# The experts' sums move into the experts' program, and TensorE takes the odd tiles

## The chip, the core and the metric

The kernel runs on one core of a Trainium2 chip. The core has a matrix engine (TensorE, PE in the profile; its weight loads are PEld), a vector engine (VectorE, DVE), an activation engine (ScalarE, ACT), a general engine (GpSimd, POOL) and SyncE (SP), which here only issues DMAs. Sixteen DMA engines move data between HBM and the on-chip memory SBUF. Products land in a second on-chip memory, PSUM. The metric is the device time of one execution in microseconds, lower is better.

## The reference, cut to what matters

A decoder layer: a state-space mixer gives h, then a mixture of experts adds to it, then a last RMSNorm. Each of the 2048 tokens goes to two experts, and its two result rows are added to h with two gates. The end, which is what the change touches, is:

```
xr = xt[row_token].reshape(n_blk, ROW_BLOCK, d)
yr = lax.map(expert_block, (xr, blk_e)).reshape(cap, d)      # blocks of 128 rows, one expert each
out = jnp.zeros((n, d), f32).at[row_token].add(yr.astype(f32) * row_gate[:, None])
h = h + out
return rmsnorm(h, ln_final)
```

with d = 1024 and rmsnorm(x, g) = x * rsqrt(mean(x * x) + 1e-6) * g.

## The kernel before, in words

The kernel is three programs one after the other, each with one instruction stream for every engine. At the end of a program all engines meet: each drains its own work, and none goes on before the last has come.

`build_mixer` computes h and the gates and leaves h in HBM (`h_d`), with the expert inputs (`hn_d`) and the tables that say which rows belong to which block. `build_experts` walks over the blocks of 128 rows, 46 in this data and 64 at most. For a block GpSimd gathers its rows, TensorE multiplies (three products each, of a high and a low part), and GpSimd scatters the 128 result rows to `y_d` in HBM, at row 2048 r + t for the r-th expert of token t. Every engine runs a loop of 32 passes with two blocks each; passes behind the last block are empty but are still run through. In the same program SP loads the 16 tiles of h (128 tokens of 1024 numbers, 0.52 MB each) into SBUF, at line 1540: the first six (`HP`) when all weights have been split, the others when the last block's first product is done, since they lie where its weights stood.

`build_combine` is the third program. For each of 16 tiles SP loads the two rows sets of y (line 1919) into one of 12 pairs of buffers (`ya`), and VectorE adds them to the h tile with two instructions that multiply by a gate and add (line 1962):

```
for r in range(2):
    nc.vector.scalar_tensor_tensor(out=h, in0=ya[i % Y][r][:, :], scalar=gates[:, i, r:r + 1], in1=h,
                                   op0=ALU.mult, op1=ALU.add).then_inc(s_sum, 1)
```

ScalarE squares the sum and adds up each row (line 1948), GpSimd turns that into 1/rms with two instructions (lines 1932 and 1934, one number in each partition), VectorE scales the tile by it and by the gain vector `gB` (line 1971), and ScalarE issues the store (line 1942). VectorE's order is: sums of tile i + 1, then the scaling of tile i. The gain vector is loaded by ScalarE at the program's start (line 1938). Semaphores carry the order: `s_ya` (rows_loaded) for y, `s_h` for h, `s_sum` (sums), `s_sq` (final_squares), `s_rs` (final_rstd), `s_o` (out_ready), `s_od` (out_stored).

Of the kernel before, what the change touches and what calls it, by code (L numbers as in the profile page):

```python
# [5 lines left out]
F32 = mybir.dt.float32  # L6
# [3 lines left out]
ALU = mybir.AluOpType  # L10
ACT = mybir.ActivationFunctionType
AX = mybir.AxisListType

P = 128
D = 1024
S = 2048
# [3 lines left out]
TAU = 8  # L20
PR = G // 2
DC = D // P
NT = S // P
# [1356 lines left out]
AT = {}  # L1380
# [10 lines left out]
HP = 6  # L1391
# [56 lines left out]
def build_experts(nc, weights, hn_d, h_d, y_d, ident, rows, blk, region):  # L1448

# [9 lines left out]
    with ctx:  # L1459
# [50 lines left out]
        s_yV = sem("y_copied_dve")  # L1510
        s_ys = [sem(f"y_stored{j}") for j in range(2)]

        block = ctx.enter_context(nc.Block())
        word = lambda eng, j, hi: eng.value_load(blk[0:1, bass.ds(j, 1)], min_val=0, max_val=hi)
        ended = lambda w: w // 16
# [7 lines left out]
        @block.sync  # L1523
        def _(sp):


            with sp.Fori(0, NE - 1) as i:
                e = word(sp, i + (NBT + 2), NE - 1)
                for j in range(NPC):
                    sp.wait_ge(s_pL, NPC * i + (NPC + j + 1 - RAW))  # L1530
                    region.load_piece(sp, weights, e, j, i + 1)


            assert D * (NT - HP) <= 3 * 2 * PC and (NPC * NE) % RING == 0
            last = last_block(sp)
            sp.wait_ge(s_pL, NPC * NE)
            for i in range(NT):
                if i == HP:
                    sp.wait_ge(s_1, last + 1)
                sp.dma_start(h_tile(region, i), tile_rows(h_d, i // TAU, i % TAU)).then_inc(region.s_h[i], 16)  # L1540

        @block.gpsimd
        def _(pool):
# [40 lines left out]
            pool.wait_ge(s_ys[1], 16 * ((last + 1) // 2))  # L1584
            pool.wait_ge(s_xg[0], 16 * ((last + 4) // 2))
            pool.wait_ge(s_xg[1], 16 * ((last + 3) // 2))

        @block.scalar
        def _(act):
# [82 lines left out]
            with act.Fori(0, NB // 2) as i:  # L1672
                for j in range(2):
                    x = 2 * i + j
                    with act.If(x < last + 1):
                        with act.If(x < last):
                            step(x + 1, 1 - j, False)
                            act.nop()
                        with act.Else():
                            hidden_high(x)  # L1680
                            copy_y(x, j)
                            act.nop()
                        act.nop()

        @block.vector
        def _(dve):
# [85 lines left out]
            with dve.Fori(0, NB // 2) as i:  # L1772
                for j in range(2):
                    x = 2 * i + j
                    with dve.If(x < last + 1):
# [6 lines left out]
                            dve.nop()  # L1782
                        dve.nop()

        @block.tensor
        def _(pe):
            def transpose_rows(x, j, half):
# [89 lines left out]
                            pe.nop()  # L1877
                        pe.nop()


def build_combine(nc, ln_final, h_d, y_d, out, gates, region):

    Y = 12
    ctx = ExitStack()
    with ctx:  # L1885
        def sb(name, shape, dt=F32):
            return ctx.enter_context(nc.sbuf_tensor(name, shape, dt))

        def sem(name):
            return ctx.enter_context(nc.semaphore(name))  # L1890

        ht = [h_tile(region, i) for i in range(NT)]
        at = D * (NT - HP)
        tiles = [region.arena[:, at + D * j:at + D * j + D] for j in range(2 * Y + 2)]
        assert at + D * len(tiles) <= AT["R7"][0]
        ya = [tiles[2 * j:2 * j + 2] for j in range(Y)]
        sq, gB = tiles[2 * Y:]
        st = sb("st", [P, 2 * NT])
        mh = sb("mh", [P, 1])
        s_h = region.s_h  # L1900
        s_ya = [sem(f"rows_loaded{j}") for j in range(Y)]
        s_g = sem("final_gain_loaded")
        s_mh = sem("minus_half")
        s_sum = sem("sums")
        s_sq = sem("final_squares")
        s_rs = sem("final_rstd")
        s_o = sem("out_ready")
        s_od = sem("out_stored")
        block = ctx.enter_context(nc.Block())

        @block.sync
        def _(sp):
            def load(i):

                if i >= Y:
                    sp.wait_ge(s_sum, 2 * (i - Y) + 2)
                for r in range(2):
                    src = y_d[S * r:S * r + S]
                    sp.dma_start(ya[i % Y][r][:, :], tile_rows(src, i // TAU, i % TAU)).then_inc(s_ya[i % Y], 16)  # L1919

            for i in range(NT):
                load(i)
            sp.wait_ge(s_od, 16 * NT)

        @block.gpsimd
        def _(pool):
            nc.gpsimd.memset(mh[:, :], -0.5).then_inc(s_mh, 1)
            pool.wait_ge(s_mh, 1)

            for i in range(NT):  # L1930
                pool.wait_ge(s_sq, i + 1)  # L1931
                nc.gpsimd.tensor_scalar(st[:, NT + i:NT + i + 1], st[:, i:i + 1], 1.0 / D, EPS, ALU.mult, ALU.add).then_inc(s_rs, 1)  # L1932
                pool.wait_ge(s_rs, 2 * i + 1)
                nc.gpsimd.tensor_tensor(out=st[:, NT + i:NT + i + 1], in0=st[:, NT + i:NT + i + 1], in1=mh[:, 0:1], op=ALU.pow).then_inc(s_rs, 1)  # L1934

        @block.scalar
        def _(act):
            act.dma_start(gB[:, :], ln_final.partition_broadcast(P)).then_inc(s_g, 16)

            def store(i):  # L1940
                act.wait_ge(s_o, i + 1)
                act.dma_start(tile_rows(out, i // TAU, i % TAU), ht[i]).then_inc(s_od, 16)

            for i in range(NT):
                act.wait_ge(s_sum, 2 * i + 2)
                if i > 0:
                    act.wait_ge(s_sq, i)
                nc.scalar.activation(sq[:, :], ht[i][:, :], ACT.Square, accum_out=st[:, i:i + 1]).then_inc(s_sq, 1)  # L1948
                if i >= 1:
                    store(i - 1)  # L1950
            store(NT - 1)

        @block.vector
        def _(dve):
            dve.wait_ge(s_g, 16)

            def add(i):
                h = ht[i][:, :]
                dve.wait_ge(s_h[i], 16)
                dve.wait_ge(s_ya[i % Y], 32 * (i // Y + 1))  # L1960
                for r in range(2):
                    nc.vector.scalar_tensor_tensor(out=h, in0=ya[i % Y][r][:, :], scalar=gates[:, i, r:r + 1], in1=h,  # L1962
                                                   op0=ALU.mult, op1=ALU.add).then_inc(s_sum, 1)
                    dve.wait_ge(s_sum, 2 * i + r + 1)

            add(0)
            for i in range(NT):
                if i + 1 < NT:
                    add(i + 1)
                dve.wait_ge(s_rs, 2 * i + 2)  # L1970
                nc.vector.scalar_tensor_tensor(out=ht[i][:, :], in0=ht[i][:, :], scalar=st[:, NT + i:NT + i + 1],  # L1971
                                               in1=gB[:, :], op0=ALU.mult, op1=ALU.mult).then_inc(s_o, 1)


def build(nc, a, out):
    W_d = nc.dram_tensor("W_d", [8 * P, 1024], F32).ap()
    T_d = nc.dram_tensor("T_d", [P, 8 * 1024], F32).ap()
    G_d = nc.dram_tensor("G_d", [2 * P, 8 * 512], F32).ap()
    h_d = nc.dram_tensor("h_d", [S, D], F32).ap()
    hn_d = nc.dram_tensor("hn_d", [S, D], F32).ap()  # L1980
    y_d = nc.dram_tensor("y_d", [2 * S + P * NBT, D], F32).ap()
    with ExitStack() as ctx:
        sb = lambda name, shape, dt: ctx.enter_context(nc.sbuf_tensor(name, shape, dt))
        ident = sb("ident", [P, P], F32)
# [10 lines left out]
        build_experts(nc, weights, hn_d, h_d, y_d, ident, rows, blk, region)  # L1995
        build_combine(nc, a["ln_final"], h_d, y_d, out[0], gates, region)
# [22 lines left out]
```

## Time and profile before

| | us |
|---|---|
| median of three runs (1920.89 to 1926.99) | 1921.55 |
| the profiled execution | 1927.63 |
| its span, from the first instruction to the last | 1925.9 |
| VectorE busy in the span | 1126.6 |
| TensorE busy in the span | 1722.5 |

A share of busy time is an average over the whole span. All that the change touches lies in its last 110 us, so rows are to be read from there. Times in rows are microseconds from the start of the span, unless they are marked ns; an engine's name with a q behind it is its sequencer, which waits, branches and issues.

### The profile page before, as it was taken

Reading aid. Unit: us, or ns where it says so; the run is one execution under the profiler, and the core shown is the slowest. Engines: PE = TensorE matmul, PEld = TensorE weight load, DVE = VectorE, ACT = ScalarE, POOL = GpSimd, SP = SyncE. Lnnn points to the kernel's source line nnn. Section 1 sums busy time; section 2 is a strip of 40 time slices with the busy share of each in tenths; the row PEclk is TensorE's granted clock in tenths of the full one; section 3 lists DMA queues with packets and bytes.
Section 4 is the critical chain, followed back from the end, with each engine's and each line's share of the span. In section 5 each row is a group of like instructions: output and inputs, shape, how many; then the busy total and the mean of one; then the engine's idle time right before and its main releaser. Section 6 shows DMA issues by size and latency. Waiting matters only on the chain. (4 is left out here: it accounts for less than half of the span.)

```text
span 1925.9 us, 30150 instructions
## 1 busy us (share of the span) xinstructions
PE 1722.5 (89%) x8144; PEld 1264.8 (66%) x8145; DVE 1126.6 (58%) x1474; ACT 739.7 (38%) x812; POOL 339.9 (18%) x405
## 2 busy tenths in 40 slices
PE   6997999899999799999669999999999999999900
PEld 3446544845454678888658888888788888888700
DVE  5954886155556241213847676666846766666648
ACT  3233322311111231111245565555736555555512
POOL 2110020000000000000023332232323322322225
PEclk9999999999999989999879999999999999999955
DMA  8106604720102401112258867677958776776877
GB/s 251 45 21 209 137 23 152 276 78 33 66 33 85 169 36 61 66 66 110 85 204 311 291 250 272 242 263 267 364 205 296 265 283 253 255 259 249 292 307 311
DMA packets 152427, 358.35 MB, mean 186 GB/s; under 512 B 24750, under 2 KB 33022, under 8 KB 151328
## 3 DMA queue, kind: packets, MB, share of 16 engines
q1 hardware_dynamic: 136048, 314.38, 46.1%
q0 software_dynamic: 13872, 34.26, 5.1%
q10 hardware_dynamic: 2448, 8.91, 1.2%
q8 instruction: 37, 0.61, 0.1%
q14 instruction: 22, 0.18, 0.0%
HBM read 308.99 MB, written 64.23 MB: 194 GB/s over the span
## 5 line engine op out<-in xcount | busy, mean ns | idle before, releaser
L1687 DVE TENSOR_TENSOR split<-raw,split (+1 forms) x188 | 430.3, 2290 | 180.3 <-ACT split L1595 170.6
L1595 ACT ACTIVATE split<-raw (+1 forms) x188 | 360.4, 1918 | 155.4 <-issue 56.9
L1798 PE MATMUL H<-split,xH 128*128 x736 | 298.7, 406 | 6.4 <-DVE split L1687 3.7
L1800 PE MATMUL H<-split,xL 128*128 x736 | 288.9, 393 | 0.0
L1799 PE MATMUL H<-split,xH 128*128 x736 | 287.6, 391 | 0.0
L1249 PE MATMUL UP<-w_out_R,hT 128*128 128x512 f32 x512 | 222.7, 593 | 2.2 <-ACT hT L610 2.2
L1089 PE MATMUL UP<-arena,hT 128*128 128x512 f32 x512 | 223.4, 595 | 0.0
L1249 PEld LDWEIGHTS UP<-w_out_R,hT 128*128 128x128 f32 x512 | 96.0, 190 | 117.5 <-issue 114.8
L1089 PEld LDWEIGHTS UP<-arena,hT 128*128 128x128 f32 x512 | 96.7, 191 | 116.0 <-issue 116.0
L1798 PEld LDWEIGHTS H<-split,xH 128*128 128x128 f32 x736 | 138.8, 189 | 43.2 <-issue 18.0
L453 POOL TENSOR_SCALAR stats<-stats 128x1 f32<-128x1 f32 x32 | 13.7, 428 | 845.3 <-ACT arena L605 595.7
L1800 PEld LDWEIGHTS H<-split,xL 128*128 128x128 f32 x736 | 138.7, 188 | 29.9
L1799 PEld LDWEIGHTS H<-split,xH 128*128 128x128 f32 x736 | 139.1, 189 | 25.7
L1798 PE MATMUL YB<-split,hH 128*128 (+1 forms) x368 | 148.8, 404 | 5.2 <-issue 2.3
L1800 PE MATMUL YB<-split,hL 128*128 (+1 forms) x368 | 144.0, 391 | 0.0
L1799 PE MATMUL YB<-split,hH 128*128 (+1 forms) x368 | 143.9, 391 | 0.0
L1548 POOL COPY idx<-token 128x1 int32 (+1 forms) x48 | 67.9, 1414 | 377.6 <-PE XB L1794 317.3
L1560 POOL COPY odx<-rows 128x1 int32 x46 | 68.9, 1498 | 245.0 <-DVE yo L1712 245.0
L893 DVE SCALAR_TENSOR_TENSOR arena<-arena,UP 128x512 f32<-128x512 f32 x32 | 22.0, 688 | 149.4 <-ACT arena L599 147.7
L1267 PE MATMUL UP<-w_out_highR,zT_high 128*128 128x512 f32 x256 | 102.5, 400 | 3.1 <-issue 2.9
L1601 ACT ACTIVATE xH<-XB 128x512 fp32r<-128x512 f32 x94 | 55.7, 592 | 121.2 <-PE XB L1794 121.2
L1268 PE MATMUL UP<-w_out_lowR,zT_high 128*128 128x512 f32 x256 | 100.6, 393 | 0.0
(289 smaller groups left out, 2361.9 us busy)
## 6 DMA issues: line engine op xcount, KB each, us to landing
raw<-in_moe_w SPq DMA_DIRECT2D x384, 512.0 KB, 4.8
arena<-in_x SPq DMA_DIRECT2D x32, 512.0 KB, 4.3
arena<-y_d SPq DMA_DIRECT2D x32, 512.0 KB, 19.0
arena<-W_d SPq DMA_DIRECT2D x16, 512.0 KB, 3.3
arena<-T_d SPq DMA_DIRECT2D x16, 512.0 KB, 4.2
arena<-G_d SPq DMA_DIRECT2D x32, 256.0 KB, 5.2
h_d<-arena SPq DMA_DIRECT2D x16, 512.0 KB, 2.9
hn_d<-arena SPq DMA_DIRECT2D x16, 512.0 KB, 2.6
```

What stands on the lines that cost most here:

```text
L1089: last = nc.tensor.matmul(UP[i % 2][:, BK * nh:BK * nh + BK], hT[i % 2][:, P * k:P * k + P], w_in_sb[:, k, BK * nh:BK * nh + BK], start=(k ...
L1249: last = nc.tensor.matmul(UP[nh][:, BK * vg:BK * vg + BK], hT[i % 2][:, P * k:P * k + P], w[:, D * vg + BK * nh:D * vg + BK * nh + BK], st ...
L1267: nc.tensor.matmul(out, zH[i % 2][:, kk], wo_k(woH, k)[:, f], start=(k == 0), stop=False)
L1268: nc.tensor.matmul(out, zH[i % 2][:, kk], wo_k(woL, k)[:, f], start=False, stop=False)
L1548: nc.gpsimd.tensor_copy(idx[j][:, :], token[:, bass.ds(x, 1)]).then_inc(s_idx, 1)
L1560: nc.gpsimd.tensor_copy(odx[j][:, :], rows[:, bass.ds(y, 1)]).then_inc(s_odx, 1)
L1595: nc.scalar.activation(out, region.raw_piece(NPC * e + j), ACT.Copy).then_inc(s_pH, 1)
L1601: nc.scalar.activation(xH[j][:, BK * half:BK * half + BK], XB[:, :], ACT.Copy).then_inc(s_xH, 1)
L1687: sub = lambda out, a, h: nc.vector.tensor_tensor(out=out, in0=a, in1=h.bitcast(F32), op=ALU.subtract)
L1798: nc.tensor.matmul(out, aH, wH[:, at], start=start, stop=False)
L1799: nc.tensor.matmul(out, aH, wL[:, at], start=False, stop=False)
L1800: return nc.tensor.matmul(out, aL, wH[:, at], start=False, stop=stop)
```

## The change

The third program is gone. What its engines did stands behind the experts' loops in the same program, and every engine but SP and GpSimd runs into it without a meeting. GpSimd raises a new semaphore, `s_all` (y_complete), when all scatters have landed; SP, ScalarE and TensorE wait for it, VectorE for what they deliver. The gain vector has a place of its own (`gF`), so ScalarE loads it ahead of that wait. SP's h tiles 6 to 13 wait for the second product of the last block but one (`s_2`), and only the last two for the last block's first product.

For the odd tiles TensorE takes over the two gated rows: ScalarE writes two diagonal matrices with the gates (`dg`, 128x128), TensorE multiplies them with the two y tiles and sums both in PSUM (`H13`, two tiles in turn), and VectorE adds the PSUM tile to h in one instruction. Buffers of odd tiles come free with the products (`s_pair`, row_pairs), not with the sums. Even tiles go as before.

```
             for i in range(NT):
                 if i == HP:
+                    sp.wait_ge(s_2, last)
+                if D * (i - HP) >= 2 * 2 * PC:
                     sp.wait_ge(s_1, last + 1)
...
+            sp.wait_ge(s_all, 1)
+            for i in range(NT):
+                if i >= Y and i % 2 == 0:
+                    sp.wait_ge(s_sum, sums(i - Y))
+                if i >= Y and i % 2 == 1:
+                    sp.wait_ge(s_pair, (i - Y) // 2 + 1)
+                for r in range(2):
+                    src = y_d[S * r:S * r + S]
+                    sp.dma_start(ya[i % Y][r][:, :], tile_rows(src, i // TAU, i % TAU)).then_inc(s_ya[i % Y], 16)
...
             pool.wait_ge(s_xg[1], 16 * ((last + 3) // 2))
+            pool.sem_inc(s_all, 1)
...
+            act.dma_start(gB[:, :], ln_final.partition_broadcast(P)).then_inc(s_g, 16)
+            def diagonals(i):
+                if i >= 4:
+                    act.wait_ge(s_pair, i // 2 - 1)
+                for r in range(2):
+                    nc.scalar.activation(dg[:, 2 * (i // 2 % 2) + r, :], ident[:, :], ACT.Copy,
+                                         scale=gates[:, i, r:r + 1]).then_inc(s_dg, 1)
...
+            act.wait_ge(s_all, 1)
+            diagonals(1)
+            diagonals(3)
+            for i in range(NT):
+                act.wait_ge(s_sum, sums(i))
+                if i > 0:
+                    act.wait_ge(s_sq, i)
+                nc.scalar.activation(sq[:, :], ht[i][:, :], ACT.Square, accum_out=st[:, i:i + 1]).then_inc(s_sq, 1)
+                if i >= 1:
+                    store(i - 1)
+                if i % 2 == 1 and i + 4 < NT:
+                    diagonals(i + 4)
...
+            def add(i):
+                h = ht[i][:, :]
+                dve.wait_ge(s_h[i], 16)
+                if i % 2 == 1:
+                    dve.wait_ge(s_pair, i // 2 + 1)
+                    nc.vector.tensor_tensor(out=h, in0=pair(i), in1=h, op=ALU.add).then_inc(s_sum, 1)
+                    dve.wait_ge(s_sum, sums(i))
+                    return
...
+            pe.wait_ge(s_all, 1)
+            for i in range(1, NT, 2):
+                pe.wait_ge(s_ya[i % Y], 32 * (i // Y + 1))
+                pe.wait_ge(s_dg, i + 1)
+                if i >= 5:
+                    pe.wait_ge(s_sum, sums(i - 4))
+                for n in range(2):
+                    for r in range(2):
+                        last = nc.tensor.matmul(pair(i)[:, BK * n:BK * n + BK], dg[:, 2 * (i // 2 % 2) + r, :],
+                                                ya[i % Y][r][:, BK * n:BK * n + BK], start=(r == 0), stop=(r == 1))
+                last.then_inc(s_pair, 1)
```

How the instructions stand is best seen on three engines. VectorE, at tiles 5 and 6 of the end, before; in brackets are the semaphores that an instruction waits for:

```order
L1962 SCALAR_TENSOR_TENSOR arena<-arena,gates 128x1024 [waits rows_loaded5,h_loaded5]
L1962 SCALAR_TENSOR_TENSOR arena<-arena,gates 128x1024 [waits sums]
L1971 SCALAR_TENSOR_TENSOR arena<-arena,st 128x1024 [waits final_rstd,sums]
L1962 SCALAR_TENSOR_TENSOR arena<-arena,gates 128x1024 [waits rows_loaded6,h_loaded6]
L1962 SCALAR_TENSOR_TENSOR arena<-arena,gates 128x1024 [waits sums]
```

VectorE, at its first four tiles, now:

```order
L1872 SCALAR_TENSOR_TENSOR arena<-arena,gates 128x1024 [waits rows_loaded0,h_loaded0,final_gain_loaded]
L1872 SCALAR_TENSOR_TENSOR arena<-arena,gates 128x1024 [waits sums]
L1867 TENSOR_TENSOR arena<-H13_0,arena 128x1024 [waits row_pairs,h_loaded1,sums]
L1881 SCALAR_TENSOR_TENSOR arena<-arena,st,gF_7314 128x1024 [waits final_rstd,sums]
L1872 SCALAR_TENSOR_TENSOR arena<-arena,gates 128x1024 [waits rows_loaded2,h_loaded2]
L1872 SCALAR_TENSOR_TENSOR arena<-arena,gates 128x1024 [waits sums]
L1881 SCALAR_TENSOR_TENSOR arena<-arena,st,gF_7314 128x1024 [waits final_rstd,sums]
L1867 TENSOR_TENSOR arena<-H13_1,arena 128x1024 [waits row_pairs,h_loaded3]
```

The two sums of an odd tile have become one tensor_tensor that waits for TensorE (row_pairs); the scaling of a tile still stands behind the sum of the next. SP, at the end of the experts, before:

```order
L1540 DMA arena<-h_d 128x1024 [waits pieces_split]
L1540 DMA arena<-h_d 128x1024 x5
L1539 REGISTER_ALU
L1540 DMA arena<-h_d 128x1024 [waits first_product]
L1540 DMA arena<-h_d 128x1024 x9
L1459 UNCONDITIONAL_BRANCH
L1911 UNCONDITIONAL_BRANCH [waits barrier_Pool_Activation_PE_DVE_SP_release]
L1919 DMA arena<-y_d 128x1024 x24
```

And SP there now:

```order
L1568 DMA arena<-h_d 128x1024 [waits pieces_split]
L1568 DMA arena<-h_d 128x1024 x5
L1568 DMA arena<-h_d 128x1024 [waits second_product]
L1568 DMA arena<-h_d 128x1024 x7
L1567 REGISTER_ALU
L1568 DMA arena<-h_d 128x1024 [waits first_product] x2
L1578 DMA arena<-y_d 128x1024 [waits y_complete]
L1578 DMA arena<-y_d 128x1024 x23
```

The meeting between the last h load and the first y load has been replaced by a wait for y_complete, and eight h loads have moved ahead of the wait for the first product. TensorE had nothing behind its loop; now, for the first three odd tiles:

```order
L1966 COMPARE_AND_BRANCH
L1987 MATMUL H13_0<-arena 128x512 [waits gate_diagonals,rows_loaded1,y_complete]
L1987 MATMUL H13_0<-arena 128x512 x3
L1987 MATMUL H13_1<-arena 128x512 [waits gate_diagonals,rows_loaded3]
L1987 MATMUL H13_1<-arena 128x512 x3
L1987 MATMUL H13_0<-arena 128x512 [waits sums,gate_diagonals,rows_loaded5]
L1987 MATMUL H13_0<-arena 128x512 x3
```

From the third odd tile on, the products also wait for the sum that read the same PSUM tile two odd tiles earlier.

## Rows read from the trace of the kernel before

**Rows 1.** Stretches of the end: each engine's busy time (instructions), granted clock, DMA share, GB/s.

```profile
1840.00:1860.00 20.00, 0.00 (x0) 0.00 (x0) 3.24 (x3) 0.67 (x1) 0.09 (x1) 0.50 0.51 175
1860.00:1880.00 20.00, 0.00 (x0) 0.00 (x0) 18.19 (x16) 6.23 (x12) 12.01 (x11) 0.50 1.02 410
```

**Rows 2.** Line 1459, the experts' end: durations in ns, then when first and last.

```profile
L1459 ACTq DRAIN  x1: 14/14/14, 1836.1 to 1836.1; - x1
...
L1459 POOLq COMPARE_BRANCH  x1: 38/38/38, 1840.6 to 1840.6; - x1
L1459 POOLq DRAIN  x1: 7739/7739/7739, 1840.8 to 1840.8; - x1
```

**Rows 3.** Line 1573, GpSimd's loop over the blocks, from 1820 us on.

```profile
L1573 POOLq ALU_OP  x10: 32/32/32, 1830.5 to 1840.0; - x10
```

**Rows 4.** DMA issues from 1828 to 1849: how many, us from issue to landing.

```profile
y_d<-yo,odx POOLq DMA_INDIRECT x1, 7.6
```

**Rows 5.** Timeline of all engines around the third program's start: start, duration, instruction.

```profile
1848.79 11.17 SPq L1919 DMA_DIRECT2D arena<-y_d  x16
...
1856.69 3.93 DVE L1962 SCALAR_TENSOR_TENSOR arena<-arena,gates 128x1024 f32<-128x1024 f32 x3 [27.16 <-DMA arena<-y_d]
```

**Rows 6.** Chain of waits that ended last, a piece of it: start, duration, what.

```profile
1866.31 1.16 ACT arena L1948 x2
...
1867.55 1.31 POOL st L1932
...
1868.93 1.60 POOL st L1934
```

**Rows 7.** Timeline of VectorE, three of the sixteen scalings.

```profile
1862.48 1.28 DVE L1971 SCALAR_TENSOR_TENSOR arena<-arena,st 128x1024 f32<-128x1024 f32 x1 [0.54 <-POOL st L1934]
...
1919.51 1.28 DVE L1971 SCALAR_TENSOR_TENSOR arena<-arena,st 128x1024 f32<-128x1024 f32 x1 [0.51 <-POOL st L1934]
1921.51 1.28 DVE L1971 SCALAR_TENSOR_TENSOR arena<-arena,st 128x1024 f32<-128x1024 f32 x1 [0.71 <-POOL st L1934]
```

**Rows 8.** VectorE's groups by line and shape: count, busy us, mean ns, idle before.

```profile
L1962 DVE SCALAR_TENSOR_TENSOR arena<-arena,gates 128x1024 f32<-128x1024 f32 x32 | 41.0, 1282 | 27.8 <-DMA arena<-y_d 27.2
...
L883 DVE TENSOR_TENSOR zT_low<-TP,zT_high 128x1024 fp32r<-128x1024 f32 x7 | 8.6, 1224 | 51.8 <-ACT zT_high L610 51.8
```

**Rows 9.** Stretches with the columns of rows 1, two near 1820 and one near 925.

```profile
1817.90:1821.40 3.50, 0.72 (x5) 0.42 (x4) 1.38 (x2) 1.19 (x2) 0.45 (x1) 0.97 1.00 357
1821.40:1824.60 3.20, 3.16 (x8) 2.48 (x9) 0.00 (x0) 0.00 (x0) 0.00 (x0) 0.50 1.03 371
924.00:927.40 3.40, 3.35 (x6) 1.56 (x6) 2.29 (x1) 0.00 (x0) 0.00 (x0) 0.58 0.01 1
```

**Rows 10.** Timeline of TensorE at f32 products of 128x512, from two stages.

```profile
26.75 7.46 PE L1089 MATMUL UP<-arena,hT 128*128 128x512 f32 x17
...
924.05 2.07 PE L1358 MATMUL AX<-arena 128*128 128x512 f32 x2 [2.87 <-DVEq L996]
925.92 1.50 PE L1359 MATMUL AX<-arena 128*128 128x512 f32 x2
```

**Rows 11.** Line 1919, y loads issued at 1854.2, and at 1884.2 and 1885.9.

```profile
DMA to landing us min/median/max: 12.5/12.5/12.5
...
DMA to landing us min/median/max: 20.3/20.6/20.9
```

**Rows 12.** Timeline in the experts: VectorE and GpSimd side by side.

```profile
1013.62 2.29 DVE L1687 TENSOR_TENSOR split<-raw,split  x1
...
1013.75 2.21 POOL L1560 COPY odx<-rows 128x1 int32 x1 [5.39 <-DVE yo L1712]
...
1015.83 0.68 DVE L1707 TENSOR_TENSOR hm<-sil,H 128x512 f32<-128x512 f32 x1
...
1016.04 0.18 POOL L1562 TENSOR_TENSOR after<-ident 1x1 f32<-1x1 f32 x1
```

**Rows 13.** DMA issues, the stores of the result: count, KB each, median us to landing.

```profile
out<-arena ACTq DMA_DIRECT2D x16, 512.0 KB, 6.5
```

More of the change, by code:

```diff
@@ L1445, in h_tile, with build_experts @@
     return region.arena[:, at:at + D]
-def build_experts(nc, weights, hn_d, h_d, y_d, ident, rows, blk, region):
+def build_experts(nc, weights, hn_d, h_d, y_d, ident, rows, blk, region, ln_final, out, gates):
     ctx = ExitStack()
@@ L1511, in build_experts @@
         s_ys = [sem(f"y_stored{j}") for j in range(2)]
+        Y = 12
+        ht = [h_tile(region, i) for i in range(NT)]
+        at = D * (NT - HP)
+        tiles = [region.arena[:, at + D * j:at + D * j + D] for j in range(2 * Y + 1)]
+        assert at + D * len(tiles) <= AT["R7"][0]
+        ya = [tiles[2 * j:2 * j + 2] for j in range(Y)]
+        sq = tiles[2 * Y]
+        gB = part("gF", D)
+        dg = region.arena[:, at + D * (2 * Y + 2):at + D * (2 * Y + 2) + 4 * P].rearrange("p (s m) -> p s m", s=4)
+        st = sb("st", [P, 2 * NT])
+        mh = sb("mh", [P, 1])
+        s_h = region.s_h
+        s_all = sem("y_complete")
+        s_ya = [sem(f"rows_loaded{j}") for j in range(Y)]
+        s_g = sem("final_gain_loaded")
+        s_mh = sem("minus_half")
+        s_dg = sem("gate_diagonals")
+        s_pair = sem("row_pairs")
+        s_sum = sem("sums")
+        s_sq = sem("final_squares")
+        s_rs = sem("final_rstd")
+        s_o = sem("out_ready")
+        s_od = sem("out_stored")
+        sums = lambda i: (3 * (i + 1) + 1) // 2
+        pair = lambda i: H13[i // 2 % 2][:, :]
         block = ctx.enter_context(nc.Block())
@@ L1586, in _ @@
             pool.wait_ge(s_xg[1], 16 * ((last + 3) // 2))
+            pool.sem_inc(s_all, 1)
+            nc.gpsimd.memset(mh[:, :], -0.5).then_inc(s_mh, 1)
+            pool.wait_ge(s_mh, 1)
+            for i in range(NT):
+                pool.wait_ge(s_sq, i + 1)
+                nc.gpsimd.tensor_scalar(st[:, NT + i:NT + i + 1], st[:, i:i + 1], 1.0 / D, EPS, ALU.mult, ALU.add).then_inc(s_rs, 1)
+                pool.wait_ge(s_rs, 2 * i + 1)
+                nc.gpsimd.tensor_tensor(out=st[:, NT + i:NT + i + 1], in0=st[:, NT + i:NT + i + 1], in1=mh[:, 0:1], op=ALU.pow).then_inc(s_rs, 1)
         @block.scalar
@@ L1683, in _, with store @@
                         act.nop()
+            act.dma_start(gB[:, :], ln_final.partition_broadcast(P)).then_inc(s_g, 16)
[5 more added lines that the diff above has]
+                                         scale=gates[:, i, r:r + 1]).then_inc(s_dg, 1)
+            def store(i):
+                act.wait_ge(s_o, i + 1)
+                act.dma_start(tile_rows(out, i // TAU, i % TAU), ht[i]).then_inc(s_od, 16)
+            act.wait_ge(s_all, 1)
+            diagonals(1)
+            diagonals(3)
+            for i in range(NT):
+                act.wait_ge(s_sum, sums(i))
[6 more added lines that the diff above has]
+                    diagonals(i + 4)
+            store(NT - 1)
         @block.vector
@@ L1783, in _ @@
                         dve.nop()
+            dve.wait_ge(s_g, 16)
+            def add(i):
[6 more added lines that the diff above has]
+                    return
+                dve.wait_ge(s_ya[i % Y], 32 * (i // Y + 1))
+                for r in range(2):
+                    nc.vector.scalar_tensor_tensor(out=h, in0=ya[i % Y][r][:, :], scalar=gates[:, i, r:r + 1], in1=h,
+                                                   op0=ALU.mult, op1=ALU.add).then_inc(s_sum, 1)
+                    dve.wait_ge(s_sum, sums(i) - 1 + r)
+            add(0)
+            for i in range(NT):
+                if i + 1 < NT:
+                    add(i + 1)
+                dve.wait_ge(s_rs, 2 * i + 2)
+                nc.vector.scalar_tensor_tensor(out=ht[i][:, :], in0=ht[i][:, :], scalar=st[:, NT + i:NT + i + 1],
+                                               in1=gB[:, :], op0=ALU.mult, op1=ALU.mult).then_inc(s_o, 1)
         @block.tensor
@@ L1878, in _ @@
                         pe.nop()
[L1881 to L1972, printed above, removed]
@@ L1994, in build @@
                     ident, rows[:, :], gates[:, :, :], blk[:, :], region, weights)
-        build_experts(nc, weights, hn_d, h_d, y_d, ident, rows, blk, region)
-        build_combine(nc, a["ln_final"], h_d, y_d, out[0], gates, region)
+        build_experts(nc, weights, hn_d, h_d, y_d, ident, rows, blk, region, a["ln_final"], out[0], gates)
 _INS = ["x", "ln_mix", "ln_ffn", "ln_final", "ssm_w_in", "ssm_lam_re", "ssm_lam_im", "ssm_log_dt", "ssm_b_re", "ssm_b_im",
```

4 lines of the change are left out of this document (3 added, 1 removed).

## The prediction

> **What bounds the kernel now.** The change touches only what follows the last expert block, so I first cut the end of the span into stretches of 20 us [rows 1]. From 1840 to 1860 nearly nothing runs: TensorE 0, VectorE 3.24 us of 20, DMA half idle. From 1860 on VectorE is busy 18.2 of 20 us while the DMA moves 410 GB/s, so two resources are close to full there, and both must be counted.
>
> The gap comes next. Line 1459 is the end of the experts' program, where all engines meet. ScalarE is there at 1836.1; GpSimd, the last, at 1840.65, and then its drain takes 7.74 us before anybody goes on [rows 2]. GpSimd is late because it runs nine empty passes of its loop until 1840.0 [rows 3]; the last scatter of y, issued at 1830.7, landed 7.6 us later, at 1838.3 [rows 4]. So the y rows were complete at 1840.65 at the latest, but SP asks for the first of them at 1848.79 and VectorE starts at 1856.69 [rows 5].
>
> After that the chain of waits alternates between VectorE's two row sums, the square on ScalarE and two small GpSimd instructions [rows 6]. The two GpSimd pieces are long, 1.31 and 1.60 us for one number in each partition. Between the first scaling (L1971, 1862.48) and the fifteenth (1919.51) lie seven pairs of tiles, so a pair costs 8.15 us [rows 7]; the last scaling ends at 1922.8. A pair's work is four row sums and two scalings, 4 x 1.282 + 2 x 1.28 = 7.69 us [rows 7, 8], and about 0.5 us waits for GpSimd.
>
> **The change part by part.** *One program.* The meeting and the 7.74 us drain go from the path. GpSimd raises y_complete right after its last wait, about 1840.7, and SP issues the first y load at 1840.8 instead of 1848.8: 8.0 us earlier. The bounds are 0 (if the increment is held by whatever the drain waited for) and 8.1. I take 8.0, since the loop's ALU rows go on about every microsecond from 1830.5 to 1840.0, right through the scatter of 1830.7 [rows 3, 4]: GpSimd's sequencer isn't held by it.
>
> *The gain vector.* Its load is issued by ScalarE at 1836.1, not together with the first y rows. It is 0.52 MB, at 410 GB/s 1.3 us of the first tile's landing. The first tile was ready 7.9 us after the first issue (1848.8 to 1856.7); now 6.6, so 1847.4. It now goes out among the h loads, which kept the DMA busy until about 1840 and end that much later, near 1842. The y rows, asked for at 1840.8, follow them in SP's queue.
>
> *h tiles sooner.* Tiles 6 to 13 wait for the second product of the block before the last, not for the last block's first product. That wait ended near 1817.9, and the DMA share was 1.00, at 357 GB/s, in the 3.5 us from there [rows 9], so the queue had work in hand: 0 us; at most the 0.3 us between two issues, hidden behind the y signal at 1840.7.
>
> *Odd tiles.* Two sums of 1.282 us become one addition that reads PSUM. The nearest row is a tensor_tensor of 128x1024 with one PSUM operand, 1.224 us [rows 8]; I take 1.22; two halves at the 0.68 us of a 128x512 one [rows 12] would be 1.36, the upper end. A pair now costs 2 x 1.282 + 1.22 + 2 x 1.28 = 6.35 us.
>
> *TensorE.* An odd tile takes four f32 products of 128x512, each of which runs as two records. At the full clock 17 records took 7.46 us, 0.44 each; at 924 us, with the granted clock at 0.58 of full, four took 3.4 us, 0.84 each [rows 9, 10]. So an odd tile is 3.5 us at 2.4 GHz and 6.7 us at 1.2 GHz. TensorE has been idle, so it starts at 1.2 GHz. After a pause near 1821 the clock came back when 3.2 us of products, from 1821.4 to 1824.6, had run at 0.50 [rows 9]. On that pattern the first odd tile takes 3.2 us (3.8 records) plus 4.2 x 0.44 = 5.0 us. From then on it runs one odd tile ahead, since two PSUM tiles alternate; cover is the rest of the pair, and without it 3.5 to 6.7 us would stand on the path.
>
> *Diagonals.* Sixteen ScalarE instructions of 128x128, two in a pair. A square of 128x1024 takes 1.16 us [rows 6], so each is between nothing and that; with two squares and two diagonals ScalarE has at most 4.6 us of work in a pair of 6.8 us (below), so it hides them; without that cover they would add up to 2.3 us to a pair.
>
> **The start.** Loads without stores come 2.53 us apart: the fifth tile landed at 1854.2 + 12.5 = 1866.7, the first by 1856.6 [rows 5, 11]. So tile 1 lands at 1849.9, when VectorE ends tile 0 (1847.4 + 2.6 = 1850.0). Then VectorE waits for TensorE until 1855.0, adds (1856.2) and scales tile 0, done 1857.5. Before, that scaling ended at 1863.8. **First term: -6.3 us.**
>
> **The pace.** Where does the wait for GpSimd go? A two-SBUF tensor_tensor of VectorE held a small GpSimd copy for 2.21 us; beside a tensor_tensor with a PSUM operand one took 0.18 us [rows 12]. So the chain of an even tile slips through the odd addition, and that of an odd tile still meets two row sums, with the same 0.5 us. A pair is 6.35 + 0.5, less the 0.05 that neighbours overlap: 6.8 us. From the first scaling to the last are 7.5 pairs: 51.0 us, where it was 59.0 (1863.8 to 1922.8). **Second term: -8.0 us.** Ends: no stall 47.6, or two stalls a pair 54.8.
>
> **DMA.** The last y rows landed at 1885.9 + 20.9 = 1906.8 [rows 11]. Now tile 5 lands at 1860.1; then each store (0.52 MB, 1.28 us at 410 GB/s) displaces loads. With a store every 3.4 us the spacing s is 2.53 + 1.28 s/3.4, 4.06 us, and tile 15 lands at 1900.7. TensorE adds 3.5 us: 1904.2. VectorE's own pace wants that sum about 1903.9 (the last scaling begins at 1857.5 + 51.0 - 1.3 = 1907.2, and addition, square and GpSimd take 3.3 of it), so the two meet: **third term +0.3 us.** A store among loads lands 6.5 us after its issue [rows 13]; if stores passed only at that rate, one by one, the spacing would be 2.53 + 1.28 s/6.5, 3.15 us, tile 15 would land near 1892 and the third term would be 0.
>
> The Trainium skill (DMA: Bandwidth & Descriptors, Queues, rings and completion order) says that a DMA engine goes round-robin between the queues that have work. It speaks against the change: by it stores take up to half the rate and are never held back, so the faster VectorE slows its own loads, and the term stays at +0.3; by the single store of the row it is 0.
>
> **Sum.** -6.3 - 8.0 + 0.3 = -14.0: a span of 1911.9 instead of 1925.9. The profiled execution took 1927.63 us, 6.1 over the median 1921.55. Taking the difference over, the median goes to **1907.5**.
>
> **The rivals.**
> 1. *The clock stays at 1.2 GHz*, because TensorE works in bursts. For it: it fell at 1821.4, after 3.5 us in which TensorE had 0.72 us of work [rows 9]. Then the last odd tile is done at 1900.7 + 6.7 = 1907.4; addition 1.2, square 1.2, GpSimd 0.9, scaling 1.3 and the 3.1 us after the last scaling give 1915.1: median 1910.8.
> 2. *The signal is late*, held as the drain was: y loads at 1848.8, the start term becomes +1.7, median 1915.5, on the edge of no change. Against it: GpSimd's empty passes run straight after the scatter.
> 3. *The DMA sets the end.* y and out are 25.2 MB, at 410 GB/s 61.4 us from 1842: 1903.4 is the floor of the span. If all but two or three stores are served before the last rows, tile 15 lands at 1901.5, and with TensorE at either clock the end is 1913 to 1916: 1908 to 1911.
> 4. *Slower: TensorE becomes the bound, in single file.* Diagonals stand on ScalarE behind the store of the tile before, and so behind a scaling on VectorE. If they came so late that each odd tile's products began only after the sum of the odd tile before, one would cost 6.7 us of products, the addition and a scaling in front of it, 9.3 us with the waits. From 1850.0 eight of these and about 7.5 us after the last end at 1931.9, median 1927.6. It decides from (1925.9 - 7.5 - 1850.0)/8 = 8.55 us an odd tile. For it: nothing but the 1.2 GHz start. Against it: the order makes diagonals two odd tiles ahead.
> 5. *Nothing is gained on VectorE* (a PSUM addition as long as the two sums, though no row is near that): start term -5.0, median 1916.5.
>
> **Chances.** Forecast 0.64; rival 1 0.12; rival 2 0.09; rival 3 0.08; rival 4 0.04; rival 5 0.03. A change under 0.3%, 5.8 us, cannot be told from none here: above 1915.8 is "same". Half of rival 2 and all of rival 5 go there: faster 0.88, same 0.08, slower 0.04. The forecast's lower end has no stall (-3.3) and a full clock from the first odd tile (-1.5): 1902.7, with the DMA's floor at 1899. I take 1901; the upper end takes in rivals 1 and 3 and stops short of 2: 1914.
>
> **What would show it.** y loads issued within 0.3 us of 1840.8 and a first sum near 1847.4; a wait of VectorE for TensorE of about 5 us once, and none over 1 us in the middle; odd additions of 1.22 us; pairs of 6.8 us; GpSimd's second instruction short for even tiles, long for odd ones; the last y rows about 1901. Wrong would be a y signal near 1848, odd tiles of 6.7 us in TensorE throughout, or VectorE waiting for y rows from the middle on.

## The result and the profile after

The changed kernel took **1915.02 us** (median of 7, 1913.22 to 1920.13), the kernel before 1921.99 us (7, 1919.06 to 1926.99) beside it: ratio **0.9962** (95% interval 0.9948 to 0.9977), 7.3 us less. The forecast was 1907.5, with a range to 1914. The profiled execution took 1920.13 us, its span is 1918.3.

The comparison was made twice more, beside the experiments: 0.9936 (0.9921 to 0.9951) and 0.9949 (0.9935 to 0.9962). The mean of the three is 0.9949, 9.8 us. By either of the later two the time would lie inside the forecast's range. This spread matters: three profiled executions of the same changed kernel issued their first h load at 1816.81, 1813.79 and 1809.58 us, in code that the change doesn't touch. A span alone can't tell 3 us here, so the stages below are measured from the last scatter of y on.

The timeline of the changed kernel, all engines, from the last scatter (start, duration, instruction, in brackets the idle time before it and what ended that):

```profile
1834.08 1.00 POOL L1602 DMA_INDIRECT y_d<-yo,odx  x1 [0.52 <-issue]
1839.47 0.40 ACTq L1733 DMA_DIRECT2D gF<-in_ln_final  x1
1844.06 19.66 SPq L1578 DMA_DIRECT2D arena<-y_d  x24
1844.07 1.28 ACT L1739 ACTIVATE arena<-ident,gates 128x128 f32<-128x128 f32 x4 [11.29 <-POOLq L1626]
...
1848.97 2.60 DVE L1872 SCALAR_TENSOR_TENSOR arena<-arena,gates 128x1024 f32<-128x1024 f32 x2 [16.08 <-DMA arena<-y_d]
1851.49 9.77 PE L1987 MATMUL H<-arena 128*128 128x512 f32 x16 [19.46 <-DMA arena<-y_d]
...
1857.95 1.22 DVE L1867 TENSOR_TENSOR arena<-H,arena 128x1024 f32<-128x1024 f32 x1 [6.38 <-PE H L1987]
...
1859.21 1.28 DVE L1881 SCALAR_TENSOR_TENSOR arena<-arena,st,gF 128x1024 f32<-128x1024 f32 x1
...
1863.53 1.28 DVE L1881 SCALAR_TENSOR_TENSOR arena<-arena,st,gF 128x1024 f32<-128x1024 f32 x1 [0.51 <-POOL st L1634]
...
1907.00 1.23 DVE L1867 TENSOR_TENSOR arena<-H,arena 128x1024 f32<-128x1024 f32 x1 [1.60 <-PE H L1987]
...
1910.35 1.28 DVE L1881 SCALAR_TENSOR_TENSOR arena<-arena,st,gF 128x1024 f32<-128x1024 f32 x1 [0.80 <-POOL st L1634]
```

The y rows are asked for 9.98 us behind the last scatter (before: 18.08, [rows 4, 5]). VectorE then waits 6.38 us once for TensorE, 0.51 us in a pair for GpSimd, 1.60 us for the last odd tile. First scaling to last: 1859.21 to 1910.35.

The same stretches as [rows 1] show the same VectorE work (18.26 of 20 us), TensorE beside it, and the granted clock at 0.58 to 1.00 of full instead of 0.50:

```profile
1840.00:1860.00 20.00, 8.51 (x14) 3.77 (x15) 4.58 (x4) 3.21 (x7) 0.86 (x3) 0.58 0.91 355
1860.00:1880.00 20.00, 12.29 (x27) 4.50 (x25) 18.26 (x16) 8.69 (x19) 12.03 (x12) 1.00 1.02 411
1880.00:1900.00 20.00, 9.10 (x16) 3.47 (x16) 18.26 (x16) 8.68 (x19) 12.03 (x12) 0.91 1.03 419
1900.00:1918.30 18.30, 5.40 (x8) 2.03 (x8) 8.64 (x7) 3.25 (x6) 4.75 (x6) 0.72 0.36 144
```

Line 1459, where a program's engines meet, has moved to the end of the kernel, and this is what [rows 2] have become (durations in ns, then when):

```profile
L1459 POOLq DRAIN  x1: 8362/8362/8362, 1909.7 to 1909.7; - x1
...
L1459 ACTq DRAIN  x1: 158/158/158, 1912.0 to 1912.0; - x1
L1459 SPq COMPARE_BRANCH  x1: 38/38/38, 1914.3 to 1914.3; - x1
L1459 SPq DRAIN  x1: 7/7/7, 1914.5 to 1914.5; - x1
```

SP, which waits for the last store, is through at 1914.5. GpSimd drains until 1918.1. In the kernel before, the 7.74 us drain stood at the experts' end and the third program's own took 0.67 us. **The drain was not removed, it was moved to the end of the kernel.** Behind the last scaling there are now 6.7 us instead of 3.07.

From the landmarks of both profiled executions, in us:

| stage | before | after | difference | forecast |
|---|---|---|---|---|
| up to the last scatter | 1830.71 | 1834.08 | +3.4 | 0 |
| last scatter to first y load | 18.08 | 9.98 | -8.1 | -8.0 |
| first y load to the end of the first scaling | 14.97 | 16.43 | +1.5 | +1.7 |
| first scaling to last | 59.03 | 51.14 | -7.9 | -8.0 + 0.3 |
| behind the last scaling | 3.07 | 6.70 | **+3.6** | **0** |

The stages behind the last scatter add up to -10.9, where -14.0 were forecast. The first row is chance: the three starts above lie 7 us apart, and this execution, 1920.13 us, was the longest of its seven.

### The profile page after: what moved, and what is told of

Same layout as the page of the kernel before. It is cut to its first block and busy times, and to the rows that moved or that the text cites. A ratio compares the mean times of both kernels' runs of the same rounds, so it can differ in the third digit from the quotient of the medians.

```text
span 1918.3 us, 30283 instructions
## 1 busy us (share of the span) xinstructions
PE 1759.8 (92%) x8208; PEld 1278.6 (67%) x8209; DVE 1115.9 (58%) x1466; ACT 745.3 (39%) x828; POOL 332.2 (17%) x405
## 5 line engine op out<-in xcount | busy, mean ns | idle before, releaser
L1599 POOL COPY odx<-rows 128x1 int32 x46 | 64.9, 1411 | 244.2 <-DVE yo L1787 244.2
```

Of the source, the lines that this page charges most:

```text
L1599: nc.gpsimd.tensor_copy(odx[j][:, :], rows[:, bass.ds(y, 1)]).then_inc(s_odx, 1)
```

## The experiments

The theory: the mechanism works as forecast, but a GpSimd drain of 8 us now sticks out 3.6 us at the end. Rivals: the sums on TensorE, or the reordered h loads, give less than they seem to.

| kernel | median us (range, runs) | ratio to before (95%) |
|---|---|---|
| *chip 1, before 1925.85* | | |
| changed, drain behind the signal | 1909.71 (1902.59 to 1912.63, 6) | 0.9919 (0.9903 to 0.9934) |
| changed, all sums on VectorE | 1917.1 (1915.83 to 1920.14, 6) | 0.9961 (0.9948 to 0.9975) |
| before, odd tiles on TensorE | 1920.42 (1918.21 to 1921.22, 8) | 0.9975 (0.9963 to 0.9987) |
| changed, h waits as before | 1911.77 (1909.62 to 1914.48, 6) | 0.9932 (0.9918 to 0.9946) |
| *chip 2, before 1923.28* | | |
| changed, again | 1912.5 (1909.59 to 1914.61, 6) | 0.9936 (0.9921 to 0.9951) |
| changed, idle products | 1913.36 (1910.7 to 1916.33, 6) | 0.9946 (0.993 to 0.9962) |
| drain early, idle products, tile 1 on VectorE | 1909.72 (1905.56 to 1911.85, 6) | 0.992 (0.9905 to 0.9936) |
| *chip 3, before 1924.03* | | |
| changed, third time | 1913.12 (1911.32 to 1915.09, 5) | 0.9949 (0.9935 to 0.9962) |
| changed, drain behind the signal, again | 1909.8 (1908.44 to 1912.66, 5) | 0.9931 (0.9917 to 0.9944) |
| changed, drain ahead of the signal | 1918.04 (1914.34 to 1920.33, 9) | 0.9971 (0.9961 to 0.998) |

**The drain, taken early.** GpSimd has nothing to do between the signal and the first tile's square, so it drains there.

```diff
             pool.sem_inc(s_all, 1)
+            pool.drain()
```

> The changed kernel with one GpSimd drain added right behind the increment of y_complete, where GpSimd has 8.8 us without work. Theory 1 (the drain at the end of the program pays for the software DMAs behind it, and the move put it at the end of the kernel): the added drain takes about 7.7 us, hidden between 1844 and 1852; the one at the end under 1 us; from the last scaling's end to the span's end 3.1 us instead of 6.7; time 3.6 us under the changed kernel, about 1911.4. Rival (the drain's length comes from the program's size or from its end, not from the DMAs before it): about 8 us at the end again, 1915, or later if GpSimd's first statistics come late.

Its lines of drain, the new one and the program's own at the end:

```profile
L1627 POOLq DRAIN  x1: 7736/7736/7736, 1831.4 to 1831.4; - x1
...
L1459 POOLq DRAIN  x1: 677/677/677, 1895.8 to 1895.8; - x1
```

The long drain runs beside the loads of y (from 1831.31 in this execution), the end is 3.07 us as before the change, and from the last scatter to the end of the span are 79.5 us instead of 84.2. Of these 4.8 us 3.6 are the end; 1.0 is a shorter wait for the last odd tile, which differs from one execution to the next. The changed kernel was not run beside it, so both were run side by side on chip 3:

> The changed kernel for the third time, beside the two below, which differ from it only in where GpSimd drains: here at the end of the program. Theory (what the change itself is worth: 14.0 us less up to the last scaling, 3.6 us more behind it, 0.5 us of other pieces): ratio 0.993 to 0.996. Landmarks as twice before: first load of y rows 10.0 us behind the last scatter, 6.7 us behind the last scaling.

> The changed kernel with GpSimd's drain right behind the signal that asks for the y rows, for the second time, now beside the changed kernel. Theory that the drain at the end costs what it adds behind the last scaling: 3.6 us shorter than the changed kernel, 3.1 us behind the last scaling. Rival (the first result was upstream chance): 0 to 1 us shorter, though the end is short.

1909.8 against 1913.12 us: 3.3 us, theory 3.6. Five executions of each leave a wide interval around it (about 1 to 5.6 us, an estimate from their spread); the end itself is plain, 3.06 us again, where it was 6.7 in every profiled execution that drains at the end.

**The drain, ahead of the signal.** The opposite edit puts the drain where the kernel before had it, and leaves the rest merged.

```diff
+            nc.gpsimd.tensor_tensor(out=tags[:, 0:1], in0=ident[0:1, 0:1], in1=ident[0:1, 0:1], op=ALU.add)
+            pool.drain()
             pool.sem_inc(s_all, 1)
```

> The changed kernel with GpSimd's drain ahead of the signal that asks for the y rows, as the experts' program had it before its end (one tiny addition stands ahead of it). Theory that the drain alone is what stood between the last scatter and the y loads, and that the meeting of the programs cost little: the first y load comes 17.7 to 18.1 us behind the last scatter, as before the change, the end 3.07 us, and the kernel 7.7 - 3.6 = about 4 us longer than the changed one and 7.7 us longer than the one with the drain behind the signal. Rival (the meeting of the programs is the cost, the drain runs beside the last rows): first y load at 10 to 12 us.

The drain and, from its timeline, the last scatter and the first y load:

```profile
L1628 POOLq DRAIN  x1: 7967/7967/7967, 1835.3 to 1835.3; - x1
```

```profile
1825.39 1.00 POOL L1603 DMA_INDIRECT y_d<-yo,odx  x1 [0.52 <-issue]
...
1843.34 6.67 SPq L1579 DMA_DIRECT2D arena<-y_d  x14
```

17.95 us between the two, as before the change. The time is 4.9 us over the changed kernel (theory 4) and 8.2 over the one with the drain behind the signal (theory 7.7). So nearly the whole worth of one program between scatter and loads is the drain's; the meeting itself costs next to nothing.

**What sets a drain's length.** In the kernel before, the last scatter had landed at 1838.3, ahead of the drain at 1840.8 [rows 2, 4], so the drain was no wait for data. GpSimd had issued 48 gathers and 46 scatters since its drain before that.

```diff
             pool.sem_inc(s_all, 1)
+            pool.drain()
+            for n in range(16):
+                pool.indirect_dma_start(out=again, out_offset=None, in_=hn_d, ...).then_inc(s_xg[0], 16)
+                pool.wait_ge(s_xg[0], 16 * ((last + 4 + 2 * n + 2) // 2))
+                nc.gpsimd.tensor_tensor(out=tags[:, n:n + 1], ...)
+            pool.drain()
+            pool.drain()
```

> The changed kernel with, on GpSimd behind the signal that asks for the y rows, a drain, then 16 gathers of one block each that are waited for one by one, then two drains (the gathers are extra work that nothing reads). Theory that a drain takes time by the number of DMAs GpSimd issued since the last one (94 indirect ones in the experts' program and 7.74 us; 8 in the mixer's program and 1.34 us): first drain 7.7 us, second about 1.3 to 2 us, third about 0.7. Rival (a fixed price as soon as any was issued): second 7.7 us too, third about 0.7. Second rival (a price that depends on the program's end only): all three under 1 us and the block's own 8.4 us. Total time says nothing here.

The three drains and the program's own:

```profile
L1629 POOLq DRAIN  x1: 7737/7737/7737, 1840.9 to 1840.9; - x1
...
L1636 POOLq DRAIN  x1: 1592/1592/1592, 1914.2 to 1914.2; - x1
...
L1637 POOLq DRAIN  x1: 52/52/52, 1915.8 to 1915.8; - x1
...
L1459 POOLq DRAIN  x1: 667/667/667, 1965.4 to 1965.4; - x1
```

7.74 us behind 94 indirect DMAs, 1.59 behind 16, 0.05 behind none, although each of the 16 had been waited for. The kernel's time, 1972.18 us in one execution, says nothing here, since the 16 gathers hold up the norm.

A drain also waits for an instruction that still runs: with the one addition ahead of it, it took 7.97 us above instead of 7.74. These two, of this run and of the changed kernel, started just behind their drains (1914.20 and 1909.73):

```profile
1914.24 0.18 POOL L1635 TENSOR_TENSOR tags<-ident 1x1 f32<-1x1 f32 x1 [1.48 <-DMA again<-hn_d,idx]
```

```profile
1909.77 0.55 POOL L1634 TENSOR_TENSOR st<-st,mh 128x1 f32<-128x1 f32 x1
```

They ended 0.23 and 0.59 us behind the start of the drains. That leaves 1.37 us for the 16 DMAs and 7.77 for the 94 of the changed kernel, and of the 0.67 at the end, behind 33 instructions of the norm and no DMA, only 0.08. The mixer's own drain, in the kernel before, gives a third count:

```profile
L59 POOLq DRAIN  x1: 1338/1338/1338, 899.3 to 899.3; - x1
```

It stands behind eight plain DMAs, of 4 to 131 KB in 1024 to 2048 pieces, where a gather moves 0.52 MB in 128 rows. The last had landed at 290.7, some 600 us earlier. A running instruction took 0.59 of the drain, so 0.75 is left for eight. With 0.05 to 0.08 us for a drain behind no DMA, all three counts come to about 0.08 us for each DMA that GpSimd issued, indirect or plain, however long ago it landed. A fixed price is excluded, and a price by pieces or bytes doesn't fit; the mechanism inside the engine stays open.

**All sums on VectorE.** The changed kernel without diagonals and products; odd tiles are summed like even ones.

```diff
-                if i % 2 == 1:
-                    dve.wait_ge(s_pair, i // 2 + 1)
-                    nc.vector.tensor_tensor(out=h, in0=pair(i), in1=h, op=ALU.add).then_inc(s_sum, 1)
-                    dve.wait_ge(s_sum, sums(i))
-                    return
```

> The changed kernel with all sixteen tiles summed by VectorE as before: no diagonals, no products. Theory 1: from the first scaling to the last 59 us instead of 51.1, first scaling 4.4 us sooner behind the y rows since VectorE doesn't wait for TensorE, 6.7 us at the end through the drain: 3.4 us over the changed kernel, about 1918.4, some 3.6 under the kernel before. Rival (one program makes the experts' part slower by its layout): the experts' landmarks are 2 us late again, as in the profile of the change, and the time is that of the kernel before.

Its groups on VectorE and GpSimd (count, busy us, mean ns, idle before):

```profile
L1854 DVE SCALAR_TENSOR_TENSOR arena<-arena,gates 128x1024 f32<-128x1024 f32 x32 | 41.0, 1282 | 16.7 <-DMA arena<-y_d 16.1
L1863 DVE SCALAR_TENSOR_TENSOR arena<-arena,st,gF 128x1024 f32<-128x1024 f32 x16 | 20.6, 1284 | 5.7 <-POOL st L1632 5.5
...
L1632 POOL TENSOR_TENSOR st<-st,mh 128x1 f32<-128x1 f32 x16 | 22.6, 1410 | 1.3
```

First scaling to last 59.42 us, as before the change (59.03), and the same 6.70 us at the end. First y load to last scaling takes 70.4 us, in the changed kernel 64.9 to 67.5 in three executions: that is what TensorE's sums are worth, 3 to 5.5 us. The rival, that one program makes the experts' part late, is not borne out by this execution: its first h load stood at 1808.74, in the kernel before at 1814.77.

**Odd tiles on TensorE alone**, in the third program of the kernel before, with its meeting and drain left in place.

```diff
 def build_combine(...):
+            for i in range(1, NT, 2):
+                ...
+                        last = nc.tensor.matmul(pair(i)[...], dg[...], ya[i % Y][r][...], ...)
```

> The kernel before, with the odd tiles on TensorE in its third program and nothing else: the meeting at line 1459 stays, h tiles as before. Theory 1: first scaling 4.4 us later behind the y rows, pace 51.1 instead of 59.0, 3.1 us at the end since no software DMA stands in that program: 3.5 us under the kernel before, about 1918.5. Rival (layout): landmarks of the experts as in the profile before, since they aren't touched; then the same time.

0.9975, 4.8 us less. VectorE's timeline at its start:

```profile
1851.41 2.60 DVE L1986 SCALAR_TENSOR_TENSOR arena<-arena,gates 128x1024 f32<-128x1024 f32 x2 [27.08 <-DMA arena<-y_d]
1859.28 1.23 DVE L1981 TENSOR_TENSOR arena<-S,arena 128x1024 f32<-128x1024 f32 x1 [5.26 <-PE S L2007]
1860.54 1.28 DVE L1995 SCALAR_TENSOR_TENSOR arena<-arena,st 128x1024 f32<-128x1024 f32 x1
```

The pace falls from 59.03 to 52.16 us, and the wait of 5.26 us for the first odd tile gives part of it back: first y load to last scaling 69.1 instead of 72.7, 3.6 us (theory 3.5).

**The h loads as before.**

```diff
                 if i == HP:
-                    sp.wait_ge(s_2, last)
-                if D * (i - HP) >= 2 * 2 * PC:
                     sp.wait_ge(s_1, last + 1)
```

> The changed kernel with the h tiles waiting as before (all but six for the last block's first product). Both theories: no change, 1915.0 within 0.1%, as the DMA has work in hand across that wait. If the h loads do set when the y rows start: 0.3 to 0.5 us later y rows.

0.9932, just below the changed kernel's three ratios (0.9936 to 0.9962), with an interval that overlaps those of two of them. The y loads follow the last scatter by 9.97 us and the first sum follows them by 4.80, no later than in the changed kernel (9.97, and 4.92 to 5.60 in three executions). So no effect of the order can be told, as forecast (0).

**Can the clock's price be had back?** VectorE waits 5.3 to 6.9 us for the first odd tile in every one of these executions. First idle products of the identity, ahead of it and between the tiles; beside it the changed kernel for comparison:

```diff
+            warm(44)
             pe.wait_ge(s_all, 1)
             for i in range(1, NT, 2):
                 ...
                 last.then_inc(s_pair, 1)
+                if i < NT - 1:
+                    warm(8)
```

> The changed kernel itself once more, beside the two below, because the five kernels so far met profiled executions that came to the experts' program up to 10 us apart (first h load at 1806.8 to 1816.8 us of the span). Theory (a drain of 8.4 us moved to the end, pace 51): ratio to before 0.993 to 0.997, last scatter to first load of y rows 10.0 us, first scaling to last 50 to 51.2 us, 6.7 us behind the last scaling. Rival (the first comparison of the changed kernel met an unlucky upstream, and the whole forecast gain is there): ratio 0.992 or below with the same 6.7 us.

> The changed kernel with idle work for TensorE: 44 products of the identity with itself ahead of its first odd tile and 8 behind each odd tile but the last. Theory that the clock is what holds the first and the last odd tile: their eight products take about 3.5 us each instead of 6.35 and 5.4 (at 2.4 GHz as in the middle of the stage), the wait of VectorE for the first falls from 6.4 to about 3.5 us, and the kernel is 3 to 4.5 us shorter than the changed one, with GpSimd's drain still at its end. Rival (the rows of y, not TensorE, hold the first and the last tile): products shorter, VectorE waits as long, less than 1 us gained.

The stretches around the start of the run with idle products, with the columns of [rows 1]:

```profile
1835.00:1840.00 5.00, 4.98 (x45) 4.79 (x43) 0.00 (x0) 1.28 (x4) 0.09 (x1) 1.00 0.66 220
1840.00:1845.00 5.00, 0.30 (x1) 0.30 (x2) 2.57 (x2) 1.15 (x2) 0.04 (x1) 1.00 0.99 337
1845.00:1850.00 5.00, 5.00 (x9) 2.00 (x8) 0.00 (x0) 0.00 (x0) 0.72 (x2) 0.66 1.03 417
```

and TensorE's timeline at the first and the last odd tile:

```profile
1844.69 5.37 PE L1992 MATMUL H<-arena 128*128 128x512 f32 x8 [4.71 <-issue]
...
1894.06 3.70 PE L1992 MATMUL H<-arena 128*128 128x512 f32 x8 [0.75 <-DMA arena<-y_d]
```

At the full clock the 44 were over by 1840, TensorE stood idle for 4.71 us until the tile's rows came, and the granted clock fell as its products ran (1.00 in the five us before, 0.66 in those from 1845): 5.37 us. The part of the theory on the first tile was therefore not tested. The last odd tile ran at the full clock, but so it did in the execution of the changed kernel beside it, and not in the third one. The last odd tile in these two, the second execution and then the third:

```profile
1895.58 3.70 PE L1987 MATMUL H<-arena 128*128 128x512 f32 x8 [3.78 <-DMA arena<-y_d]
```

```profile
1891.51 6.21 PE L1987 MATMUL H<-arena 128*128 128x512 f32 x8 [4.03 <-DMA arena<-y_d]
```

VectorE waited 0.6 us for it in the second, 3.2 in the third, 0.75 with idle products, and from the first scaling to the last it took 50.28, 52.73 and 50.29 us. So the clock is worth up to 2.6 us at this place. The pause ahead of a tile doesn't decide it alone, as one tile each of the first and the second execution of the changed kernel shows:

```profile
1875.61 3.70 PE L1987 MATMUL H<-arena 128*128 128x512 f32 x8 [3.47 <-DMA arena<-y_d]
```

```profile
1863.63 6.75 PE L1987 MATMUL H<-arena 128*128 128x512 f32 x8 [3.47 <-DMA arena<-y_d]
```

The median shows nothing gained by these idle products: 0.9946 against 0.9936.

Second, the early drain, the same idle products, and tile 1 summed by VectorE:

```diff
+            pool.drain()
...
-            for i in range(1, NT, 2):
+            for i in range(3, NT, 2):
```

> The changed kernel with GpSimd's drain taken as soon as the y loads are asked for, the idle products as in the run beside it, and tile 1 summed by VectorE, so that TensorE begins with tile 3. If the two losses add up: 3.6 us for the drain and 3 to 6 us for the clock and the first odd tile, so 6 to 10 us shorter than the changed kernel. Rival (the y rows set the end then, the last of which landed 56.9 us after the first load was asked for): the second part is capped, 4 to 6 us in all, with VectorE waiting on the loads in the last three pairs.

The first scaling begins 12.0 us after the first y load instead of 14.7, but the last still 66.7 (64.9 beside it). VectorE's waits there (us in all, times, longest):

```profile
DVE arena L1874 <- DMA arena<-y_d: 17.4, 2, 16.3
DVE arena L1869 <- PE H L1994: 5.4, 3, 2.7
```

Three waits for TensorE, 5.4 us in all, stand where the changed kernel beside it has two of 6.1, and one for rows is new. The last y rows landed 57.8 us after the first load was asked for (57.0 to 57.4 in the changed kernel), whatever was done ahead. By the landmarks 3.6 us are won at the end and 1.8 lost ahead of it; the median is 2.8 us below the changed kernel beside it, below the 4 to 6 of the rival.

## Why the prediction was wrong

**The step that failed** is the first one, "The meeting and the 7.74 us drain go from the path", together with "the 3.1 us after the last scaling". They do go from between scatter and y loads: -8.1 against -8.0. But the merged program ends at line 1459 too, GpSimd's drain there has all 94 DMAs behind it, and GpSimd reaches it only after its last norm, at 1909.73. Of its 8.36 us 4.8 lie beside the last scaling and the stores, 3.6 stick out. -14.0 + 3.6, and 0.5 more that the other terms gave, are the -10.9 of the landmarks. Moving only the drain gave 3.3 us back, and moving it ahead of the signal took 8.2.

[rows 2, 4] would have told: the drain began 2.5 us after the last scatter had landed, so it wasn't waiting for it, and a cost without a wait goes where its instruction goes. The Trainium skill (VectorE: DVE Perf Modes, "The DRAIN you can't avoid") speaks of drains of about 12 ns, on all engines, that the runtime puts at a kernel's start and end. Those here stand at the ends of the kernel's own programs: ScalarE's 14 ns [rows 2] and SP's 7 are of that size, GpSimd's 7739 and 8362 ns are not.

**The signal** was right: GpSimd's increment passed at 1844.0, 10 us behind the scatter, 0.1 from the forecast; rival 2 is out.

**The start** came out (-6.6 for -6.3) by luck in part, with two sizes off against each other. The first tile was ready 4.9 us after the first load, forecast 6.6; the first odd tile's products took 6.33 us, forecast 5.0. They ran almost wholly at 1.2 GHz: the pattern of one stretch [rows 9] didn't carry over, and in other executions VectorE waited 5.3 to 6.9 us for them.

**The pace** was right in its mechanism and in each part of a pair: additions of 1.22 us, pairs of 6.77 us (forecast 6.8), one stall of 0.51 in a pair, GpSimd's pieces short beside the odd addition (0.55 to 0.58) and long beside row sums (1.29 and 1.60, as in [rows 6]). Rival 5 falls with it, and rival 4: TensorE ran ahead in the middle, where its eight products took 3.67 to 5.40 us.

But the term's size, -8.0, came out by luck. "7.5 pairs" counts half a pair too much at the end: the last scaling follows the fifteenth by 2.0 us in [rows 7] and by 2.09 here, not by 3.4. Seven pairs and that are 49.5 us, -9.5, and 49.44 us is what the early drain's second execution took, where VectorE waited for no last odd tile. The 1.60 us of that wait here, forecast as the third term's +0.3, bring 49.5 to the 51.14 of the table.

**The DMA.** The last y rows landed at 1901.06, close to the forecast's 1900.7 by chance: the first load was asked for at 1844.06 instead of 1840.8, so they came 57.0 us behind it, forecast 59.9. Then the last odd tile's products took 5.40 us, most of it at the lower clock, forecast 3.5, and VectorE waited 1.60, so rivals 1 and 3 are both there in small. While both have work, stores and loads move about the same, as a stretch from 1875 to 1880 shows (queue: packets, MB, share):

```profile
q1 hardware_dynamic: 302, 1.07, 52.3%
q10 hardware_dynamic: 268, 1.03, 50.1%
```

From 1862 to 1900 stores moved 5.78 of 15.80 MB, 37%. Passed one by one, each in its 6.5 us, they would have moved 20% of 410 GB/s (an estimate from [rows 13]), so that case of the prediction is out. This agrees with the round-robin of the Trainium skill (DMA: Bandwidth & Descriptors, Queues, rings and completion order).

**What stays open.** -10.9 by landmarks is 0.9943; the first comparison's interval ends at 0.9948, the other two contain it. Its 3 us less are not explained by a stage; the same kernel reached its h loads 7 us apart in three executions. Without them, or without the drain's 3.6 us, the time would have lain inside the forecast's range. Nor was the gain vector's earlier load run alone: the first tile was ready 4.9 us after the first load instead of 7.9, a gain of more than the 1.3 us forecast for it. The drain has no part in that, since it was 5.00 with the drain ahead of the signal.

## What to carry to other kernels

When two programs become one, ask of each instruction at their boundary whether it waits or works: a wait can vanish, work turns up again at the next boundary. A GpSimd that has issued many DMAs owes a drain; have it pay where it is idle, not where the kernel ends. And where the code ahead of a change scatters by more than the change is worth, measure from the last event ahead of it.

## What the runs showed of the hardware

A GpSimd drain takes time by the number of DMAs that GpSimd issued since the last one, long after they landed: 7.74 us for 94, 1.37 for 16, 0.75 for 8 and 0.05 to 0.08 for none, without the instruction that still ran. A TensorE at the full clock fell to the lower one after 4.7 us without products in front of the first odd tile, and that tile's eight products took 5.37 us, where 3.60 to 3.70 stand at the full clock.
